# The roped key's product in two column halves of the array, its angle products in six smaller VectorE operations

## What was changed

The product of the roped key uses only the 64 plain columns of w_in: they are loaded into columns 0 to 63 of the array for tokens 0 to 255 and into columns 64 to 127 for tokens 256 to 511, so that 16 matmuls of 64 columns by 256 tokens stand where 8 of 128 by 512 stood, and the bank holds token halves one below the other in its first 256 columns. VectorE makes the products with the angles straight from the bank, the exchange of halves included: six operations of 256 tokens (one of 64 rows and two of 32 rows for each token half) in place of one of 128 rows by 512 and a copy of 64 rows by 512. The subtraction, the addition and the two copies into kdup stay. The bank is given back after the sixth operation (v_kr counts 10 to a group, where it counted 6).

```diff
--- before.py
+++ after.py
@@ -243,7 +243,7 @@
                     sp.dma_start(out=xres[:, tt, :], in_=x_t[n, tt]).then_inc(d_xres[tt], 16)
 
                 if n + 1 < NG:
-                    sp.wait_ge(v_kr, 6 * n + 4)
+                    sp.wait_ge(v_kr, 10 * n + 8)
                     sp.dma_start(out=posi, in_=pos_g[n + 1:n + 2, :].broadcast_to([128, TG])).then_inc(d_pos, 16)
                 for tt in range(4):
                     sp.wait_ge(v_fin, 8 * n + 2 * tt + 2)
@@ -323,8 +323,14 @@
                 if n == 0 and i in (0, 1, 2, 3, 4, 6, 11, 15):
                     pe.wait_ge(d_win[(0, 1, 2, 3, 4, 6, 11, 15).index(i)], 16)
                 for kc in range(8):
-                    m = pe.matmul(banks[bank][:], lhsT=w_in_bf[:, ORDER[i], kc, :], rhs=xT[:, n % 2, kc, :],
-                                  start=(kc == 0), stop=(kc == 7))
+                    if i == KR_AT:
+
+                        for a in range(2):
+                            m = pe.matmul(banks[bank][64 * a:64 * a + 64, 0:256], lhsT=w_in_bf[:, KR, kc, 0:64],
+                                          rhs=xT[:, n % 2, kc, 256 * a:256 * a + 256], start=(kc == 0), stop=(kc == 7))
+                    else:
+                        m = pe.matmul(banks[bank][:], lhsT=w_in_bf[:, ORDER[i], kc, :], rhs=xT[:, n % 2, kc, :],
+                                      start=(kc == 0), stop=(kc == 7))
                 m.then_inc(p_chunk, 1)
 
             def early_chunk(n, i):
@@ -362,7 +368,7 @@
                 if j >= 8:
                     kind, i = MIDDLE[j - 8]
                     if kind == CHUNK and i == KR_AT:
-                        pe.wait_ge(v_kr, 6 * n + 1)
+                        pe.wait_ge(v_kr, 10 * n + 6)
                     elif kind == CHUNK:
                         pe.wait_ge(a_chunk, NA * n + act_no(i) + 1)
                     elif i < 4:
@@ -622,16 +628,21 @@
                 t0 = n % NTG * TG
                 ve.wait_ge(p_chunk, NCH * n + KR_AT + 1)
                 ve.wait_ge(a_sin, n + 1)
-                ve.tensor_tensor(out=scrX[:], in0=banks[bank_of(CHUNK, KR_AT)][:], in1=tabT[:], op=ALU.mult).then_inc(v_kr, 1)
-                ve.wait_ge(v_kr, 6 * n + 1)
-                ve.tensor_copy(out=tabu[0:64, :], in_=scrX[64:128, :]).then_inc(v_kr, 1)
-                ve.wait_ge(v_kr, 6 * n + 2)
+                bank = banks[bank_of(CHUNK, KR_AT)]
+                for a in range(2):
+                    cs, r = slice(256 * a, 256 * a + 256), 64 * a
+                    ve.tensor_tensor(out=scrX[0:64, cs], in0=bank[r:r + 64, 0:256], in1=tabT[0:64, cs], op=ALU.mult).then_inc(v_kr, 1)
+                    ve.tensor_tensor(out=tabu[0:32, cs], in0=bank[r + 32:r + 64, 0:256], in1=tabT[64:96, cs],
+                                     op=ALU.mult).then_inc(v_kr, 1)
+                    ve.tensor_tensor(out=tabu[32:64, cs], in0=bank[r:r + 32, 0:256], in1=tabT[64:96, cs],
+                                     op=ALU.mult).then_inc(v_kr, 1)
+                ve.wait_ge(v_kr, 10 * n + 6)
                 ve.tensor_tensor(out=kdup[0:32, t0:t0 + TG], in0=scrX[0:32, :], in1=tabu[0:32, :],
                                  op=ALU.subtract).then_inc(v_kr, 1)
                 ve.tensor_tensor(out=kdup[32:64, t0:t0 + TG], in0=scrX[32:64, :], in1=tabu[32:64, :],
                                  op=ALU.add).then_inc(v_kr, 1)
 
-                ve.wait_ge(v_kr, 6 * n + 4)
+                ve.wait_ge(v_kr, 10 * n + 8)
                 ve.tensor_copy(out=kdup[64:96, t0:t0 + TG], in_=kdup[32:64, t0:t0 + TG]).then_inc(v_kr, 1)
                 ve.tensor_scalar(out=kdup[96:128, t0:t0 + TG], in0=kdup[0:32, t0:t0 + TG], scalar1=-1.0, scalar2=None,
                                  op0=ALU.mult).then_inc(v_kr, 1)
```

## The computation

```python
SPLITS = (512, 256, 64, 512, 512, 512)     # q, kv, k_rope, gate_a, u, gate_b

def apply_rope(t, cos, sin):
    t1, t2 = jnp.split(t, 2, axis=-1)      # 32 columns each
    return jnp.concatenate([t1 * cos - t2 * sin, t1 * sin + t2 * cos], axis=-1)

h = x @ w_in                               # x (32, 2048, 1024)
x_q, x_kv, k_rope_raw, gate_a, u_pool, gate_b = split(h)
q = rms_norm(x_q) @ w_uq                   # 4 heads of 128 + 64 columns, the 64 are roped
kv = rms_norm(x_kv) @ w_ukv                # 4 heads: key 128, value 128
k_rope = apply_rope(k_rope_raw, cos, sin)  # one roped key of 64 columns for all heads
s = (q_nope @ k_nope.T + q_rope @ k_rope.T) * 192 ** -0.5
y_a = (softmax(causal(s)) @ v) * silu(gate_a)
y_b = pool_branch(u_pool) * silu(gate_b)   # trailing means of 2, 4, 8, 16 tokens
x = layer_norm(2 ** 0.25 * x + concat(y_a, y_b) @ w_out)
```

## Where the time went without the edit

| | |
|---|---|
| time, median of 2 runs | 1345.01 us (1344.82 to 1345.19) |
| profiled execution: its own time | 1346.01 us |
| its span on the slowest core | 1345.0 us |
| spans of the 8 cores | 1342.5 to 1345.0 us |
| TensorE matmul busy | 1292.1 us, 96% |
| VectorE busy | 775.1 us, 58% |
| ScalarE busy | 790.5 us, 59% |
| GpSimd busy | 177.2 us, 13% |
| chain that ended last, share of TensorE | 93% |
| granted TensorE clock, mean of the core | 0.994 of full speed |

### Its profile

How to read it: one execution, slowest core, us unless ns; L and a number is a source line. 1 busy time by engine, 2 the same in 40 slices (tenths; PEclk the granted TensorE clock), 3 DMA queues, 4 the chain that set the end, 5 groups by cost and what they waited for, 6 DMA issues and landing times.

```text
span 1345.0 us, 26219 instructions; the slowest of 8 cores (1342.5 to 1345.0 us)
## 1 busy us (share of the span) xinstructions
PE 1292.1 (96%) x7968; PEld 672.3 (50%) x7968; DVE 775.1 (58%) x1432; ACT 790.5 (59%) x1633; POOL 177.2 (13%) x369
## 2 busy tenths in 40 slices
PE   4799999999999999999999999999999999999996
PEld 1444545546544454544644455464554445455463
DVE  0557656383386847446258675627438684754825
ACT  2245665657646475765864556575665456566483
POOL 3021110200203030120111102020020301102000
PEclk9899999999999999999999999999999999999998
DMA  9942223040131404123023232303204141220301
GB/s 161 239 112 79 88 63 103 7 133 28 33 133 33 134 1 116 51 61 105 2 63 103 64 102 48 118 1 94 72 1 126 42 127 37 79 88 1 126 2 63
DMA packets 28502, 102.20 MB, mean 76 GB/s; under 512 B 3536, under 2 KB 3664, under 8 KB 27600
## 3 DMA queue, kind: packets, MB, share of 16 engines
q1 hardware_dynamic: 22320, 77.64, 16.8%
q0 software_dynamic: 6048, 22.87, 9.8%
HBM read 89.82 MB, written 33.55 MB: 92 GB/s over the span
## 4 chain that ended last, share of the span: by engine, by line
PE 93%; DMA 3%; issue 1%; ACT 1%; DVE 1%; POOL 1%; ACTq 0%; DVEq 0%; POOLq 0%; SPq 0%
PE pb L326 38%; PE pb L487 17%; PE pb L411 9%; PE pb L450 8%; PE pb L452 8%; PE pb L356 6%; PE pb L350 2%; PE pb L346 2%; DMA w_in_bf<-w_in 1%; DMA Vaug<-w_ut 1%; ACT pT L569 1%; PE pb L469 1%; PE pb L317 1%; POOL pT L301 1%; PE pb L387 0%
## 5 line engine op out<-in xcount | busy, mean ns | idle before, releaser
L326 PE MATMUL pb<-xT,w_in_bf 128*128 128x512 bf16 x2432 | 556.4, 380 | 20.2 <-DMA xT<-x_tr 16.7
L326 PEld LDWEIGHTS pb<-xT,w_in_bf 128*128 128x128 bf16 x2432 | 235.1, 98 | 293.9 <-issue 25.6
L569 ACT ACTIVATE pT<-pb 128x512 bf16<-128x512 f32 (+3 forms) x640 | 319.2, 534 | 49.9 <-PE pb L452 32.8
L411 PE MATMUL pb<-Vaug,pT 128*128 128x129 bf16 x2176 | 228.2, 220 | 10.3 <-POOL pT L301 10.3
L411 PEld LDWEIGHTS pb<-Vaug,pT 128*128 128x128 bf16 x2176 | 168.9, 98 | 127.7 <-issue 17.0
L487 PE MATMUL pb<-w_out_bf,yT 128*128 128x512 bf16 x1024 | 227.7, 381 | 2.3 <-DVE yT L790 0.6
L450 PE MATMUL pb<-qn,Kn 128*128 128x512 bf16 (+3 forms) x640 | 222.1, 347 | 0.0
L452 PE MATMUL pb<-qr,kdup 128*128 128x512 bf16 (+3 forms) x640 | 221.5, 347 | 0.0
L301 POOL TENSOR_SCALAR_AFFINE_SELECT pT<-pT 128x128 bf16<-128x128 bf16 x256 | 79.0, 321 | 1018.8 <-ACT pT L569 1014.4
L770 DVE RECIPROCAL rs<-pb 128x2 f32<-128x2 f32 x128 | 21.7, 170 | 320.9 <-PE pb L411 315.9
L487 PEld LDWEIGHTS pb<-w_out_bf,yT 128*128 128x128 bf16 x1024 | 98.2, 98 | 121.9 <-issue 9.4
(11 more groups left out here) (92 smaller groups left out, 1123.2 us busy)
## 6 DMA issues: line engine op xcount, KB each, us to landing
xres<-x SPq DMA_DIRECT2D x64, 512.0 KB, 7.9
out<-xres SPq DMA_DIRECT2D x63, 512.0 KB, 2.7
xT<-x_tr POOLq DMA_DIRECT2D x32, 512.0 KB, 8.2
scrX<-positions SPq DMA_DIRECT2D x16, 256.0 KB, 8.7
w_in_bf<-w_in POOLq DMA_DIRECT2D x2, 1024.0 KB, 39.4
w_out_bf<-w_out POOLq DMA_DIRECT2D x1, 2048.0 KB, 69.9
Vaug<-w_ut SPq DMA_DIRECT2D x1, 2048.0 KB, 17.6
Kn<-w_uq SPq DMA_DIRECT2D x1, 1536.0 KB, 33.8
```

What stands on the lines that cost most here:

```text
L326: m = pe.matmul(banks[bank][:], lhsT=w_in_bf[:, ORDER[i], kc, :], rhs=xT[:, n % 2, kc, :], start=(kc == 0), stop=(kc == 7))
L411: m = pe.matmul(banks[pb][:, g0:g0 + 129], lhsT=pT[:, step % 4, ql * 128:(ql + 1) * 128], rhs=Vaug[:, kb, h, :], start=(kb == 0 and ql % 2 ...
L569: act.activation(out=pT[:, step % 4, c0:TG], in_=banks[s % 4][:, c0:TG], func=AF.Exp, scale=SCALE).then_inc(a_exp, 1)
```

## On the chip

The kernel now needs 0.94% more time.

The changed kernel takes 1.0094 times the time of the kernel before (95% interval 1.0080 to 1.0108), so 1357.7 us against 1345.01, some 12.6 us more. The two profiled executions took 1346.01 and 1357.67 us.

What follows compares the result with a forecast made beforehand. The prediction took TensorE, busy 96% of the span, as the bound. TensorE's saving turns into a wait, and 15 holds of 0.65 us add 10 us to 1345.01 us: likeliest 1355 us, range 1347 to 1363.

Steps and rivals of the forecast that it cites:

- VectorE's start does not follow TensorE's saving: Roped key on VectorE: it starts when ScalarE's sine comes, after 3.25 us idle, whenever TensorE's product is done.
- The price of the six operations: Roped key on VectorE: six operations at about 0.425 us, about 2.75 us for 1.32, so later work comes about 1.4 later.
- The slack: Between head 2's key ending and chunk 14's load beginning in the kernel before: 0.84 us, some 0.1 of it a handover.
- The hold-up: Chunk 14 on TensorE waits for head 2's key: about 0.65 us later per group, 10 us over 15 groups.
- That the saving does not matter: Roped key's chunk on TensorE: halves save 0.86 us a group, 13.8 us over 16, but this turns into a wait.
- Nothing behind takes it back: After chunk 14, TensorE is full to the group's end, so the 10 us of delay stays.
- The rival ways: Two other outcomes: VectorE's delay hides, at best 1331 us; or halves and loads gain no overlap, near 1368 us.
- That the slack is wider in other groups: Head 2's key in other groups: VectorE's delay hides, 0.86 us is kept, at best 1331 us; no separate chance given.
- That the halves do not run side by side: Roped key's product on TensorE: no parallel halves, 16 loads of 98 ns unhidden, near 1368 us; no separate chance given.

## Looking back

### Why the prediction was right

The main cause: VectorE makes the angle products of the roped key in 2.78 us where it took 1.32, so that the key of head 2, which it reads out of the PSUM bank that a later product of TensorE (gate chunk 14) needs, is done later than TensorE gets to that chunk, and TensorE stands idle 1.10 us there in each of the 15 groups that follow another, 16.5 us in all. What the column halves save, 0.62 us a group, is lost in that wait, and chunk 14 still starts 0.68 us later than before. With the six VectorE operations alone, and the product as it was, the kernel took 1357.4 us, as much as the changed one (1357.7, against 1345.0 before); with the column halves alone it took 1337.2; with the whole change, and only the keys of heads 2 and 3 moved ahead of a layer norm on VectorE, 1344.1.

The times below are counted from the start of the last 48 products of the output projection, in the last group. The rows are that start and chunk 14 in the kernel before, and that start in the changed kernel.

```profile
1235.63 10.52 PE L487 MATMUL pb<-w_out_bf,yT 128*128 128x512 bf16 x48
...
1263.25 1.89 PE L326 MATMUL pb<-xT,w_in_bf 128*128 128x512 bf16 x8
```

```profile
1246.39 10.52 PE L493 MATMUL pb<-w_out_bf,yT 128*128 128x512 bf16 x48
```

- **VectorE's start does not follow TensorE's saving.** The prediction held that VectorE begins the roped key when ScalarE's sine is there, not when the product is. Before and after, it was idle 3.25 us until the sine came. So nothing that TensorE gained in that chunk could reach VectorE. Right.
- **The price of the six operations.** Forecast from operations of other lines: 0.425 us each, 2.75 us in all, a delay of about 1.4. Measured: 0.42 each, 2.78 in all, and a delay of 1.46 us at the subtraction. The keys came later still: against that start the keys of heads 2 and 3 (one row of two) started at 25.89 us before and at 27.47 after, 1.58 later. The 0.12 us in between is told in the last section.
- **The slack.** Forecast: 0.84 us from head 2's key to the load of chunk 14, of which 0.1 for the handover, leaves 0.74. It was wider, since the load before ran 0.21 us ahead of its matmul and after only 0.04: the matmul, not the load, is what must not be late. Counted so, from the key's end at 1262.20 with 0.11 for the handover and 0.04 for the load, to the matmul at 1263.25, it was 0.90. A kernel that makes the angle products in three VectorE operations, with TensorE's product as it was, delays the subtraction by 0.25 us and head 2's key by 0.37, and took 1345.1 us, no more than before.
- **The hold-up.** 0.65 us forecast, 1.58 - 0.90 = 0.68 worked out, and counted from the same start the matmuls of chunk 14 began at 27.62 us before and at 28.30 after, 0.68 later. Fifteen groups make 10.2 us. The mechanism is the one forecast; that the size came out so close is luck, since the delay and the slack were both forecast too small, by 0.18 and 0.16 us, and the two misses cancel.
- **That the saving does not matter.** The prediction took 0.86 us for the halves and said that the end would not depend on it. They gave 0.72 in the chunk (1.00 us in place of 1.72) and lost 0.10 ahead of it, where the roped key's products began 10.45 us after those 48 products had started, 10.35 before. This term was over-sized by 0.24 us, and it did not enter: the kernel with the six operations alone has only half of the wait for keys, 8.3 us in place of 16.6, and the same time (1357.4 us).
- **"Nothing behind takes it back."** Right, and something is added: in the three groups that begin a later sequence, where VectorE has more pooling to do ahead of the attention, the queries came late too and TensorE waited 1.1 us more in all. The forecast of 1355 us left that out. In two other groups the middle stage was 0.28 us longer again, in the changed kernel and in the one with the six operations alone: in the same two VectorE began the roped key 0.28 us later in the kernel before as well (16.21 us after those 48 products had started, 15.93 in most groups), and there the slack hid it. Why the sine comes later in these two is open. With 10.2 us these make 11.9, where 11.5 were measured from the first attention to the last; the rest of the 12.6 us of the whole time lies in the start and the end of the program or in the noise.
- **The rival ways.** That the slack is wider in other groups was not so: it was the same in most, and in those two 0.28 us narrower. That the halves do not run side by side was not so either: 16 products of 256 columns in 1.00 us are 0.062 us each, while one of 512 takes 0.216. The Trainium skill says the same of the array's tiles (TensorEngine Tiling (Array Packing), Key Properties: different tiles can load and multiply in parallel, and a change of tiling mode drains the engine); the trace agrees on the first, and the 0.10 us ahead of the chunk and the 0.14 by which it is longer than half of 1.72 us fit the second, though no run here parts a drain from other causes.

### What to carry to other kernels

A faster product on the busiest engine is worth what its readers let through: find, for each bank that comes round again, who reads it and when, and compare the slack there with what the change adds on the reading engine. Splitting a VectorE operation by columns costs a fixed part for each piece where the pieces don't overlap (0.42 us for 256 columns, 0.69 for 512), and using fewer rows gives nothing back (0.42 for 64 rows and for 32); a product laid out for TensorE's sake that makes its reader take six operations for two can cost more than it saves, as here, where the saving, 7.8 us on its own, became a loss of 12.6. And when the reader's order can be changed, put first what the bank ring waits for: that alone was worth 13.6 us here, until the next late reader took over.

### What the runs showed of the hardware

Whether two small VectorE operations overlap depends on where their rows start. In a kernel that made the angle products in three operations, the first two, of 64 rows by 256 and both starting at the same rows, took 0.75 us together, 0.41 each by their mean: the second started about 0.34 us after the first. In the changed kernel the small ones, each reading PSUM from other rows than the one before, started 0.45 us apart, each only after the one before had ended. So the chain of six paid its full length six times over.

The same shows where nothing was changed. These are the rows of the layer norm of block 2 and of the keys behind it, first in the changed kernel, then in the one with the halves alone.

```profile
1268.68 1.28 DVE L698 SCALAR_TENSOR_TENSOR xres<-xres,mv,lnb_bc 128x1024 f32<-128x1024 f32 x1 [0.17 <-DVE xres L693]
...
1270.00 1.29 DVE L710 TENSOR_TENSOR Kn<-pb,rinvkv 128x512 bf16<-128x512 f32 x2
```

```profile
1249.83 1.28 DVE L695 SCALAR_TENSOR_TENSOR xres<-xres,mv,lnb_bc 128x1024 f32<-128x1024 f32 x1 [0.17 <-DVE xres L690]
...
1251.03 1.28 DVE L707 TENSOR_TENSOR Kn<-pb,rinvkv 128x512 bf16<-128x512 f32 x2
```

The key starts 1.32 us after the layer norm in the changed kernel and 1.20 us after it with the halves alone (and in the kernel before): there it overlaps the end of the operation before it, here it does not. What differs ahead of it is the last read of PSUM, which began at row 64 in the changed kernel and at row 0 in the other; with the six operations alone it began at row 96, with three operations at row 64, and in both the key again started 1.32 us behind. Where the read began at another row than 0 it also covered fewer rows (32 or 64, not 128), and at the key no run parts the two. The Trainium skill has a rule that fits (VectorE: DVE Perf Modes, Two Vector instructions with no wait between them): an operation whose input from PSUM starts in another group of 32 rows than the last read from there waits for every earlier one to end. The traces agree with it at each of these places; they show it costing 0.12 us at a key, and 0.11 us at an operation of 256 columns (0.45 in place of 0.34).
